# Last stage of a mixture-of-experts layer: all six expert rows of a token summed on TensorE, instead of two or four of them

**Profile.** One profiled execution on the slowest core, in us unless ns is written; L12 is line 12 of the kernel. 1 busy time (PEld: TensorE's weight loads), 2 busy tenths in 40 slices (PEclk: granted clock), 3 DMA queues, 4 the chain that ended last, 5 costly groups with the idle time before them and its releaser, 6 DMA issues.

```text
span 1982.5 us, 33059 instructions
## 1 busy us (share of the span) xinstructions
PE 1786.4 (90%) x12221; PEld 1202.5 (61%) x12221; DVE 608.7 (31%) x1287; ACT 409.3 (21%) x958; POOL 329.7 (17%) x545
## 2 busy tenths in 40 slices
PE   4999987699987999997999999889999999999966
PEld 3777632388873655554777746666666666666632
DVE  1331026344425454442000025911111111111147
ACT  2010034211213334443000002111111111111121
POOL 4000000153300102332000000012222222222210
PEclk9999988699957999998999999999999999999988
DMA  8212136100002438997301042149999999999976
GB/s 284 85 43 96 43 139 212 46 3 2 12 14 98 156 104 282 331 340 278 145 16 69 1 170 69 64 188 394 385 386 384 372 387 384 383 388 380 383 246 246
DMA packets 127043, 396.96 MB, mean 200 GB/s; under 512 B 31320, under 2 KB 33370, under 8 KB 105302
## 3 DMA queue, kind: packets, MB, share of 16 engines
q1 hardware_dynamic: 101654, 333.00, 44.7%
q0 software_dynamic: 25280, 62.46, 9.0%
HBM read 381.64 MB, written 36.54 MB: 211 GB/s over the span
## 4 chain that ended last, share of the span: by engine, by line
PE 73%; DMA 11%; DVE 7%; issue 5%; ACT 3%; SPq 1%; POOL 0%; ACTq 0%; DVEq 0%; POOLq 0%
PE psum L2529 12%; PE psum L2383 10%; PE psum L1917 9%; DMA arena<-in_w_exp_up 7%; PE psum L2534 3%; PE psum L2559 3%; PE psum L2394 3%; PE psum L2272 3%; PE psum L2565 2%; PE psum L2326 2%; PE psum L2288 2%; PE psum L2290 2%; DMA arena<-in_b_ada 1%; PE psum L1861 1%; PE psum L2026 1%
## 5 line engine op out<-in xcount | busy, mean ns | idle before, releaser
L2529 PE MATMUL psum<-arena 128*128 128x256 f32 x1024 | 231.6, 383 | 8.2 <-DMA arena<-in_w_exp_up 7.0
L2529 PEld LDWEIGHTS psum<-arena 128*128 128x128 f32 x1024 | 192.7, 190 | 58.8 <-issue 30.4
L2383 PE MATMUL psum<-arena 128*128 128x288 f32 x768 | 191.6, 412 | 15.0 <-DMA arena<-in_w_in 10.8
L1917 PE MATMUL psum<-arena 128*128 128x292 f32 (+1 forms) x736 | 183.9, 411 | 2.0 <-DVE arena L1260 2.0
L2383 PEld LDWEIGHTS psum<-arena 128*128 128x128 f32 x768 | 148.0, 193 | 58.4 <-issue 15.6
L1917 PEld LDWEIGHTS psum<-arena 128*128 128x128 f32 (+1 forms) x736 | 137.1, 187 | 48.8 <-issue 8.5
L685 POOL TENSOR_TENSOR arena<-arena 64x256 f32<-64x256 f32 x102 | 75.1, 737 | 447.6 <-DVE arena L1370 408.5
L1769 DVE TENSOR_TENSOR arena<-arena,psum 128x256 f32<-128x256 f32 x64 | 22.8, 356 | 334.4 <-ACT arena L1126 334.4
L2534 PE MATMUL psum<-arena 128*64 128x256 f32 x1024 | 117.8, 379 | 2.0 <-issue 0.9
L2559 PE MATMUL psum<-arena 128*128 128x512 f32 x256 | 115.2, 592 | 0.0
L2534 PEld LDWEIGHTS psum<-arena 128*64 128x64 f32 x1024 | 83.9, 134 | 46.7 <-issue 24.8
(11 more groups left out here) (489 smaller groups left out, 2587.1 us busy)
## 6 DMA issues: line engine op xcount, KB each, us to landing
arena<-in_w_exp_gate SPq DMA_DIRECT2D x64, 1024.0 KB, 8.2
arena<-in_w_exp_up SPq DMA_DIRECT2D x64, 1024.0 KB, 11.4
arena<-in_w_exp_down SPq DMA_DIRECT2D x64, 1024.0 KB, 12.0
arena<-in_cache_v POOLq DMA_DIRECT2D x128, 256.0 KB, 5.5
arena<-in_cache_k SPq DMA_DIRECT2D x128, 256.0 KB, 5.2
arena<-in_w_ada SPq DMA_DIRECT2D x12, 2048.0 KB, 20.8
arena<-in_w_in SPq DMA_DIRECT2D x10, 2048.0 KB, 8.0
arena<-ykD SPq DMA_DIRECT2D x3, 3072.0 KB, 17.2
```

Of the source, the lines that this page charges most:

```text
L1917: ins = pe.matmul(psum[0:M, banks[k], 0:NCOL // 2], w[:, c, :], hT[:, c, NCOL // 2 * k:NCOL // 2 * (k + 1)], start=(c == 0), stop=(c == DC ...
L2383: ins = pe.matmul(psum[:, b0 + half, 0:NT // 2], w[:, a, col], src[:, a, NT // 2 * half:NT // 2 * (half + 1)], start=(a == 0), stop=(a == ...
L2529: ins = pe.matmul(psum[:, 2, EFF * k:EFF * k + EFF], hgT[0][:, c, :], wgu[0][:, k, c, :], start=(c == 0), stop=(c == DC - 1))
```

**Old kernel.**

- time, median of 3 runs: 1978.6 us (1971.29 to 1979.13)
- span of the profiled execution: 1982.5 us (this execution has no time of its own beside its span)
- PE busy over the span: 1786.4 us (90%)
- DVE busy over the span: 608.7 us (31%)
- last expert's last row store issued: 1914.65 us
- first load of the last stage issued: 1917.38 us
- first and last matmul start of the last stage: 1928.22 us, about 1972 us

**Computes.**

```python
    wsel = wsel / jnp.sum(wsel, axis=-1, keepdims=True) * ROUTED_SCALE
    gate = jnp.sum(jax.nn.one_hot(eidx, N_EXPERTS, dtype=F32) * wsel[..., None], axis=1)
    ...
    act = jax.nn.silu(hg) * hu * gate[..., None].astype(hg.dtype)
    routed = jnp.einsum('tef,efd->td', act, p['w_exp_down'])
    shared = (jax.nn.silu(h @ p['w_sh_gate']) * (h @ p['w_sh_up'])) @ p['w_sh_down']
    return routed + shared
    ...
    x = x + g2[:, None] * lax.map(lambda t: moe_ffn(t, p), h2)
    y = rmsnorm(x, p['normf_g'])
```

**Modification.** ScalarE builds six diagonal matrices for every row tile (two for the first tile and four for the others before), in another place of the on-chip memory, since they take more of it. TensorE multiplies all six rows of a tile. VectorE takes the sum from PSUM, multiplies it by the gate and adds it to the residual, and no longer reads the row buffers. SyncE's wait for VectorE ahead of the loads into a used buffer is gone.

```diff
-        mix = [view(small0 + 512 * k, 4, 128) for k in range(NTT)]
+        mix = [view(PM0 + 3584 + 768 * k, TOPK, 128) for k in range(NTT)]
...
                     if q >= 3 and (half == 0 or q == NTT - 1):
                         sp.wait_ge(sum_ps, 2 * n + 2)
-                        sp.wait_ge(x1_done, 10 + 2 * n + 2)
...
             for q, i in enumerate(yk_order):
-                for k in range(2 if q == 0 else 4):
+                for k in range(TOPK):
                     ins = act.activation(mix[q][:, k, :], ident, ACT.Copy, scale=wsel[:, i, k:k + 1])
                 ins.then_inc(mix_ready, 1)
...
-                n, landed, v = yk_of(q, half)
-                acc, x, y = h2[0:r, i, c], x1[0:r, i, c], ykb[n]
-                dve.wait_ge(landed, v)
-                summed = psum[0:r, 2 * (q % 2) + half, :]
-                if q == 0:
-                    then(dve.tensor_scalar(acc, y[0:r, 2, c], wsel[0:r, i, 2:3], None, ALU.mult))
-                    for k in range(3, TOPK):
-                        then(dve.scalar_tensor_tensor(acc, y[0:r, k, c], wsel[0:r, i, k:k + 1], acc, ALU.mult, ALU.add))
-                    dve.wait_ge(sum_ps, 2 * q + half + 1)
-                    then(dve.tensor_tensor(acc, acc, summed, ALU.add))
-                else:
-                    dve.wait_ge(sum_ps, 2 * q + half + 1)
-                    then(dve.scalar_tensor_tensor(acc, y[0:r, 4, c], wsel[0:r, i, 4:5], summed, ALU.mult, ALU.add))
-                    then(dve.scalar_tensor_tensor(acc, y[0:r, 5, c], wsel[0:r, i, 5:6], acc, ALU.mult, ALU.add))
-                then(dve.tensor_tensor(acc, acc, g2b[0:r, kind, c], ALU.mult))
+                acc, x = h2[0:r, i, c], x1[0:r, i, c]
+                dve.wait_ge(sum_ps, 2 * q + half + 1)
+                then(dve.tensor_tensor(acc, psum[0:r, 2 * (q % 2) + half, :], g2b[0:r, kind, c], ALU.mult))
                 done(dve.tensor_tensor(x, x, acc, ALU.add), x1_done)
...
-                    on_pe = 2 if q == 0 else 4
-                    for k in range(on_pe):
+                    for k in range(TOPK):
                         ins = pe.matmul(psum[0:r, 2 * (q % 2) + half, :], mix[q][0:r, k, 0:r], ykb[n][0:r, k, 512 * half:512 * half + 512],
-                                        start=(k == 0), stop=(k == on_pe - 1))
+                                        start=(k == 0), stop=(k == TOPK - 1))
                     ins.then_inc(sum_ps, 1)
```

**After the run.** Change in run time: +0.71%.

The changed kernel takes 1991.25 us, the median of 11 runs (1988.34 to 1996.49), against 1976.85 us for the kernel before in as many runs. The ratio is 1.0071, 95% interval [1.0055, 1.0088]: 14.0 us slower, between 10.9 and 17.4 us. The forecast was 1989 us, between 1983 and 1994 us, from a sum of +10.8 us; the time lies in that range, and the measured difference is larger than the sum.

What follows compares the result with a forecast made beforehand. TensorE was to bound the last stage, ending at 1985.8 us; 0.2, 1.45 and 5.85 us behind it gave 1993.3 against 1982.5 us, +10.8 us. On the 1978.6 us median: 1989 us, 8 times in 10 between 1983 and 1994 us.

Steps and rivals of the forecast that it cites:

- a sum of +10.8 us: Whole kernel: forecast end of 1993.3 us against 1982.5 us in the old trace, +0.54% on the median of 1978.6 us.
- the bound moves from VectorE to TensorE: Last stage: VectorE's four passes per half tile become two, about 1.45 us; TensorE, with 120 instructions, sets the pace.
- each instruction costs 0.43 us at full clock, 120 instead of 72: TensorE's last stage: 24 instructions per row tile, one every 0.43 us; the 64 after 1958.4 us need 27.4 us.
- TensorE would not wait for data: Last two loads: buffers free at about 1955 and 1965 us, some 8 us per load, rows wanted at 1975 us or later.
- the tail behind TensorE is 7.5 us: After TensorE's end at 1985.8 us: 0.2 us handover, 1.45 us VectorE passes, 5.85 us of today's tail.
- the clock rises some 12 us after the first matmul: Start of TensorE's last stage: granted clock 0.50 for 12 us as before, costing 6 us against full clock.
- 57.6 us were forecast for TensorE's piece: TensorE's last stage: first 56 instructions end at 1958.4 us again, the other 64 end at 1985.8 us.
- 1.00 from about 1940 us on: TensorE's last stage: granted clock 0.50 at first, full from about 1940 us in the old trace, expected to stay so.

**Why the time came out at +14 us, and the step of the forecast that missed.**

The main cause of the outcome: the change moves the last stage from VectorE to TensorE, whose 120 matmul instructions take 63.9 us in one piece without a wait, and those on 64x64 of the array leave its clock at half speed for 24.2 us instead of 11.7. Most of the 14.0 us comes with the first tile: with two of its six rows left on TensorE and four on VectorE, as before the change, and all six on TensorE in the other tiles, the kernel took 1978.2 us, 0.17% above the kernel before. With all 120 instructions on 128x128, and the clock kept up ahead of them by 16 filler matmuls of the source in TensorE's idle time, the piece is 51.7 us and the kernel takes 1980.1 us instead of 1991.3.

Point by point:

- **That the bound moves from VectorE to TensorE: right.** VectorE, busy 7.80 of 9 us in the midst of the stage before, is busy 16.03 of 38 us after, and the chain runs through all 120 instructions of TensorE in one piece. The passes taken from VectorE were on the path before, but what replaced them there is longer.
- **That each instruction costs 0.43 us at full clock, 120 instead of 72: right.** Weight loads at 1951.25 and 1951.68 us show the step, and with filler and wide first tile 120 at full clock took 51.7 us, 0.431 us each. (64 x 0.43 us is 27.5 us, where the forecast has 27.4.)
- **That TensorE would not wait for data: right.** Its 120 instructions ran in one piece without a wait. With SyncE's wait for VectorE put back, the kernel took 1990.6 us against 1991.3, and TensorE's piece was 63.6 us against 63.9. Freeing the row buffers earlier is worth nothing that the time shows once TensorE sets the pace.
- **That the tail behind TensorE is 7.5 us: right.** It was 7.3 us.
- **That the clock rises some 12 us after the first matmul, as before, "the work being dense from the same start": wrong.** This is the step that failed. It stayed at 0.50 for 24.2 us. The forecast took the rise from the old trace as a matter of time and density. It was a matter of which matmuls ran: in the old trace 7.1 of the 11.7 us were the first tile's eight instructions on 64x64, and the change makes them 24, that is 20.5 us. The term was mis-sized by 24.2 - 12 = 12.2 us at half clock, which cost 6.1 us: 57.6 us were forecast for TensorE's piece, 57.6 + 6.1 = 63.7 us are due by this account, and 63.87 us were measured. The forecast's "1.00 from about 1940 us on" did not hold to the end of the old trace either: TensorE ran at 0.50 again from about 1967.2 to 1970.6 us, off the chain, which changes nothing in the sum.

Two changes of the first tile alone show it. On 128x128, at the same number of instructions and columns, the clock rose after 3.3 us and the piece took 53.4 us. With 8 small instructions instead of 24 it rose after 9.8 us, and the piece (104 instructions) took 49.9 us; the kernel took 1978.2 us, 0.17% above the kernel before [0.05%, 0.29%]. With only SyncE's wait put back and nothing changed on TensorE, a second trace had 23.7 us at half clock. From the first matmul on 128x128 to the rise there were 4.6 us in the kernel before, 3.6 in the changed one, and 3.3, 2.8 and 3.1 us in these three. The page "TensorE: Matmul & The Clock Gate" of the Trainium skill, in its section on the HAM clock gate (HAM is the hardware's monitor of TensorE's activity), states that the idle default is 1.2 GHz and that sustained matmul activity brings 2.4 GHz. By that rule, taken without regard to the tile's shape, the clock would have come up in the first tile; the traces agree for matmuls on 128x128, and for those on 64x64 the measurement decides: 20.5 us of them without a gap left it at 0.50. Shown is only that they did not lift a clock that was down. With 16 filler matmuls on 128x128 right ahead of them, the trace has the clock at 1.00 through all 24 instructions of the first tile.

With the right term the sum would have been +10.8 + 6.1 = +16.9 us, and the two traces differ by 16.8 us in the last stage. The timed difference is 14.0 us [10.9, 17.4], which holds the 16.9 us and just leaves out the 10.8. That 1991.25 us lies only 2 us above the forecast of 1989 us, and inside its range, is in part luck: a term was off by more than half of the sum, the timed difference came out 2.9 us below the corrected sum, and the forecast started from a median of three runs, 1978.6 us, where eleven gave 1976.85 us. What stays open: the timed gains of three variants over the changed kernel (6.7 us with the first tile on 128x128, 10.7 us with that tile as before, 9.5 us with wide tile and filler, by the ratios) are each 2.6 to 3.8 us below what the single traces give (10.5, 14.0 and 12.1 us). Executions of one kernel differ in their mean granted clock (the changed one had 0.947 at 1988.3 us and 0.941 at 1996.5 us), so time at half clock differs between them; in which stretch was not measured. Open too is the filler ahead of the unchanged first tile on 64x64: its trace held the clock and shows a piece of 51.9 us, yet the kernel took 1990.1 us, the traced execution itself 1988.6 us.

**What to carry to other kernels.**

Before work is moved to TensorE, multiply its instructions by their step at the clock that they will run at, and look for what they do to the clock: here 16 more matmul instructions on a 64-row tile cost 16 x 0.85 = 13.6 us, not 6.9, because they stood first after an idle stretch and on a quarter of the array. Here the small tile was better run on the whole array, with zeros in the added part of the weights (53.4 instead of 63.9 us for the same work), or left in part to VectorE (49.9 us, the kernel 10.7 us faster). When a trace shows a clock rise, ask what ran right before it, not only how long the engine had been busy.

**What the runs showed of the hardware that was not expected.**

- At half clock, dense float32 matmuls on 64x64 of the array did not bring the clock up: 20.5 us of them in the changed kernel, in a second trace with the same work on TensorE and behind a filler on 64x64, each time with the rise 2.7 to 3.6 us after the first matmul on 128x128.
- At full clock they did hold it for a time: through 10 us of them behind a filler on 128x128, and through 13.9 us of filler on 64x64. There it fell in the 1.40 us gap behind them, at about 1927.9 us, while gaps of 1.22 us behind a filler on 128x128 left it up in two traces. What tells the two apart is not settled.
- Sixteen matmuls of the source on an unused PSUM bank in TensorE's idle time cost nothing that could be seen ahead of the stage. Together with a first tile on 128x128 they gave 1980.1 us instead of 1991.3, alone 1990.1 us.
